# Diagonal scores of a gated linear recurrence: elementwise product summed by ones, in place of four fp32 products

**Trace summary.** The page is one execution under the profiler, slowest core; times in us unless marked ns, Lnnn a source line. Parts: engine busy times, 40 slices in busy tenths (PEclk is TensorE's granted clock), DMA queues, the critical chain, the costliest instruction groups (busy, mean ns, idle before and its releaser), DMA issues.

```text
span 1918.7 us, 22003 instructions
## 1 busy us (share of the span) xinstructions
PE 1906.9 (99%) x9224; PEld 1603.5 (84%) x9224; DVE 1481.1 (77%) x1103; ACT 957.4 (50%) x751; POOL 23.7 (1%) x85
## 2 busy tenths in 40 slices
PE   9999999999999999999999999999999999999998
PEld 8889999988888888888888888888888888888886
DVE  6656788966887787786887877888588687786885
ACT  6444444435554454453553556655346355454453
POOL 1000000000000000000000030000000000000000
PEclk9999999999999999999999999999999999999999
DMA  8655444454476467575484775447557467576582
GB/s 288 197 178 172 152 155 154 138 191 153 141 265 231 148 239 249 186 253 197 175 280 137 251 264 165 153 175 282 181 194 260 134 233 257 171 268 199 187 285 88
DMA packets 216987, 385.12 MB, mean 201 GB/s; under 512 B 6001, under 2 KB 55234, under 8 KB 216642
## 3 DMA queue, kind: packets, MB, share of 16 engines
q1 hardware_dynamic: 216672, 383.29, 58.4%
q10 hardware_dynamic: 226, 0.55, 0.1%
HBM read 381.72 MB, written 2.10 MB: 200 GB/s over the span
## 4 chain that ended last, share of the span: by engine, by line
PE 98%; DVE 1%; ACT 0%; issue 0%; DVEq 0%; POOL 0%; ACTq 0%; POOLq 0%
PE main L1656 39%; PE main L1662 19%; PE aux L1678 9%; PE main L1598 8%; PE aux L1682 5%; PE main L1600 4%; PE main L1678 4%; PE main L1682 2%; PE aux L1605 2%; PE aux L1770 1%; PE main L1705 1%; PE main L1706 1%; PE main L1704 1%; PE main L1690 0%; DVE lo L1024 0%; PE aux L1711 0%
## 5 line engine op out<-in xcount | busy, mean ns | idle before, releaser
L652 ACT CAST hi<-raw 128x2048 fp32r<-128x2048 f32 (+1 forms) x401 | 764.2, 1908 | 730.9 <-PE main L1662 377.7
L1024 DVE TENSOR_TENSOR lo<-raw,hi 128x2048 fp32r<-128x2048 f32 x328 | 746.2, 2289 | 243.8 <-ACT hi L652 243.8
L1656 PE MATMUL main<-hi,act 128*128 128x512 f32 x1712 | 407.7, 390 | 0.0
L1656 PE MATMUL main<-hi,mid 128*128 128x512 f32 x1632 | 389.2, 391 | 0.7 <-DVE mid L1297 0.7
L1656 PEld LDWEIGHTS main<-hi,act 128*128 128x128 f32 x1712 | 320.0, 188 | 66.2 <-DVE act L1329 0.2
L1656 PEld LDWEIGHTS main<-hi,mid 128*128 128x128 f32 x1632 | 304.6, 188 | 64.9 <-DVE mid L1297 2.5
L1598 PE MATMUL main<-act,hi 128*128 128x512 f32 x640 | 226.7, 397 | 0.0
L1015 DVE TENSOR_TENSOR lo<-raw,hi 128x2048 fp32r<-128x2048 f32 x71 | 162.4, 2290 | 73.0 <-ACT hi L652 73.0
L1662 PE MATMUL main<-lo,act 128*128 128x512 f32 x856 | 211.5, 389 | 0.0
L1662 PE MATMUL main<-lo,mid 128*128 128x512 f32 x816 | 201.6, 389 | 0.0
L1662 PEld LDWEIGHTS main<-lo,act 128*128 128x128 f32 x856 | 160.7, 188 | 33.3
(11 more groups left out here) (190 smaller groups left out, 1418.9 us busy)
## 6 DMA issues: line engine op xcount, KB each, us to landing
raw<-in_ffn_w_gate SPq DMA_DIRECT2D x108, 1024.0 KB, 5.3
raw<-in_ffn_w_up SPq DMA_DIRECT2D x88, 1024.0 KB, 7.4
raw<-in_ffn_w_down SPq DMA_DIRECT2D x88, 1024.0 KB, 5.1
raw<-in_ab_w_in SPq DMA_DIRECT2D x55, 1024.0 KB, 5.1
raw<-in_ab_w_out SPq DMA_DIRECT2D x16, 1024.0 KB, 5.0
raw<-in_pool_w SPq DMA_DIRECT2D x4, 1024.0 KB, 5.5
xn<-in_x SPq DMA_DIRECT2D x4, 512.0 KB, 7.9
raw<-in_ab_w_in SPq DMA_DIRECT2D x2, 512.0 KB, 6.1
```

The lines of the kernel that those rows point to most:

```text
L652: return nc.scalar.copy(out_, in_)
L1024: V.tensor_tensor(lo[:, split_at(t), :], src, hi[:, split_at(t), :].bitcast(F32), ALU.subtract).then_inc(lo_ready, 1)
L1656: mm(o2[:, h, :], lhs[:, k0 + n, c, h * P:(h + 1) * P], w_hi, start=(first and c == 0 and n == 0), stop=False)
```

**Timings so far.**

| | us |
|---|---|
| median of three runs | 1919.6 |
| lowest, highest | 1918.92, 1919.97 |
| the profiled execution | 1920.46 |
| its span, first to last instruction | 1918.7 |
| PE busy (matmuls) | 1906.9 |
| PE weight loads busy | 1603.5 |
| DVE busy | 1481.1 |
| ACT busy | 957.4 |
| POOL busy | 23.7 |

**Task.**

```python
f = lower_bound + (1.0 - lower_bound) * jax.nn.sigmoid(fa)
q, log_f, k = silu(qa), log(f), 1.0 - f              # 8 heads of 128 channels
decay = exp(where(causal, g_cum[t] - g_cum[s], -inf))
att = einsum('bhtk,bhtsk,bhsk->bhts', q, decay, k)   # scores of token t with token s <= t
o_intra = einsum('bhts,bhsv->bhtv', att, v)
```

**Modification.** The four fp32 products at L1787 are replaced. DVE multiplies q by k elementwise into `xl[1]` at j = 3, right after q. ACT copies that to `mid[:, 6:8, 0]` as fp32r, after its sigmoid of q. DVE at j = 4, ahead of level 0, writes the remainder to `mid[:, 6:8, 1]`. PE at j = 5 sums over the channels by two products of 512 columns with the matrix of ones, which leaves each token's own score in every row; the multiplication by the identity at j = 5 on DVE stays and now picks it from there. PE waits for `qk_lo`, not for `q_ready`.

```diff
@@ semaphores @@
+        qk_made = sem("qk_made")
+        qk_hi = sem("qk_hi")
+        qk_lo = sem("qk_lo")
@@ ACT, hg_own @@
                 if j == 3:
                     need(sc, divided, p.times(3) + (PAIRS + 2))
                     sigmoid(q, xl[1]).then_inc(q_sig, 1)
+                    need(sc, qk_made, p + 1)
+                    copy(mid[:, 6:8, 0, :], xl[1]).then_inc(qk_hi, 1)
@@ DVE, hg_own @@
                     need(ve, q_sig, p + 1)
                     mul(q, q, xl[1]).then_inc(q_ready, 1)
                     need(ve, q_ready, p + 1)
+                    need(ve, f_ready, p + 1)
+                    mul(xl[1], q, k).then_inc(qk_made, 1)
                 elif j == 5:
@@ DVE, hg_own @@
                 elif j == 4:
                     need(ve, f_ready, p + 1)
                     need(ve, hg_out, p)
+                    need(ve, qk_hi, p + 1)
+                    V.tensor_tensor(mid[:, 6:8, 1, :], xl[1], mid[:, 6:8, 0, :].bitcast(F32), ALU.subtract
+                                    ).then_inc(qk_lo, 1)
+                    need(ve, qk_lo, p + 1)
                     chain.settle()
                     level(p, 0)
                     level(p, 1)
@@ PE, hg_own @@
                 if j == 5:
-                    need(pe, q_ready, p + 1)
+                    need(pe, qk_lo, p + 1)
                     need(pe, hg_rms, p)
                     if p.stride == 0:
                         pe.wait_ge(sb_out, PAIRS)
-                    for h in range(2):
-                        for n in range(2):
-                            ins = mm(aux[:, 3, (2 * h + n) * P:(2 * h + n + 1) * P], k[:, h, n * P:(n + 1) * P],
-                                     q[:, h, n * P:(n + 1) * P], start=True, stop=True)
+                    for c in range(2):
+                        ins = mm(aux[:, 3, :], ones_r[:], mid[:, 6:8, c, :], start=(c == 0), stop=(c == 1))
                     ins.then_inc(diag_done, 1)
```

**Estimate beforehand.** PE, busy 99% of the span, was taken as the bound. Three pairs at 2.06 us (+6.2) less 0.4 in pair 0 gave +5.8 us on the 1919.6 median: 1925.4 us, range 1921.8 to 1927.4.

**Effect.** The kernel needs nearly the same time, 0.28% more.

The changed kernel takes 1923.68 us (median of nine executions, 1922.12 to 1926.05), the kernel before 1919.4 us (nine, 1917.73 to 1919.97). The ratio is 1.0028, with a 95% interval of 1.0020 to 1.0037: slower, by 3.8 to 7.1 us. The forecast was +5.8 us; the medians differ by 4.3 us, and the ratio amounts to 5.4. The profiled execution has a span of 1924.3 us, 5.6 us above that of before.

A forecast was written before the change was run, and what follows sets the result against it.

The forecast's parts named there:

- What PE gains: Sum before level 0: 0.47 us replaces 0.89, gain 0.42 us a pair; kept in pair 0, used up in pairs 1 to 3.
- The chain on DVE and ACT: DVE's L1278 waits for ACT's output copy behind the added copy; level 0 starts at 249.22, not 246.36: 2.86 us late.
- self-wait: DVE waiting for itself, taken as 0.26 us; lateness 2.34 if the two added ones cost nothing.
- the hand-off from ACT to DVE: L1278 on DVE starts 0.04 us after ACT's output copy, at 247.32 after 247.28.
- lateness - 0.90 + 0.10: PE at level 3: DVE's 2.86 less margin 0.90 at the keep of level 1 plus wake-up 0.10 is 2.06 us a pair.
- The restart: PE after a stop: 0.05 us wake-up and some 0.05 for the load not done ahead, taken as 0.10 us.
- some 2.5 us of idle time on PE a pair: Expected in pairs 1 to 3 before the sum, levels 0 and 1 and level 3, ended by DVE; none in pair 0.
- The sum: Whole kernel: +6.2 us for three pairs less 0.4 in pair 0, +5.8 us.
- The clock rival: PE's three stops within 12 us drop the clock once a pair: +5.1 us on top, 1930.5 us; chance 0.04.
- given back later: After the stage PE is the bound to the end, so the loss isn't given back.
- The hidden chain: Added chain fits in PE's margins if DVE is under 0.48 us late: net -1.7 us, 1917.9 us; chance 0.06.
- only DVE's own work counts: ACT's part overlaps; DVE 1.4 to 1.9 us late, PE 0.6 to 1.1 a pair, 1921.0 to 1922.5 us; chance 0.10.

The follow-up runs named there:

- PE's part alone: The kernel before, with the four fp32 products replaced by two 512-column products of the ones, nothing added on DVE or ACT: ratio 0.9990.
- one needless product: The kernel before, with one unused 512-column DVE product ahead of level 0: lateness 0.66 us, costs nothing.
- order on ACT: The changed kernel, with ACT in pairs 1 to 3 copying the finished pair's output first and the product of q and k after it: ratio 1.0009.
- remainder on POOL: The changed kernel with ACT's output copy first, the product's remainder made by POOL and the product kept in the output gate's place: ratio 1.0011.
- three needless products: The kernel before, with three unused 512-column DVE products ahead of level 0: lateness 2.11 us, pairs 1.4 and 1.3 us longer.
- the chain without the sum: The changed kernel with PE's four fp32 products kept, waiting for q only; the split product is made but not used: ratio 1.0028.
- the two kernels without them: The chain without the sum, ratio 1.0028, and the changed kernel with two unused 512-column PE products each ahead of levels 0 and 1, ratio 1.0037.
- a stop of 3.06 us: From the changed kernel with four needless DVE products ahead of level 0: lateness 5.45 us, pairs 1.1 to 2.0 us above 58.97 us.

**Why the prediction was right.**

**What PE gains**, 0.42 us a pair: right (0.43 with PE's part alone, 53.89 us), and so was that it survives in pair 0 only. There the sum and level 0 in the kernel before, then in the changed one, are 0.89 and 0.47 us apart, and no stop follows:

```profile
194.40 1.06 PE L1787 MATMUL aux<-work 128*128 128x128 f32 x8
195.29 1.90 PE L1770 MATMUL aux<-work 128*128 128x64 f32 x16
```

```profile
194.39 0.63 PE L1797 MATMUL aux<-mid,ones_r 128*128 128x512 f32 x2
194.86 1.90 PE L1781 MATMUL aux<-work 128*128 128x64 f32 x16
```

**The chain on DVE and ACT.** The place was right: L1278 held by ACT, 1.43 us where I had said about 1.2. The size was 0.25 us too high, 2.61 against 2.86. The term that was mis-sized is the self-wait: I gave 0.26 to each of three places. Between the product of q and that of q and k it is about 0.03 (two operations in 1.36 us), ahead of the subtraction it is 0.09 and ahead of level 0 0.19. That takes off 0.47, not 0.25. A second term gave 0.22 back: for the hand-off from ACT to DVE I had put 0.04, measured from DVE to ACT. ACT's second copy ends at 245.47 + 1.14 = 246.61 and L1289 starts at 246.87, 0.26 us later. This is also why the gap ended by ACT is 1.43 and not 1.2.

**From lateness to PE.** The step "lateness - 0.90 + 0.10" is the heart of the prediction, and all pairs without a dip fall on it to about 0.1 us (here pairs 1 and 2; pair 3 has its own length before, 54.26 us, and agrees as well):

| kernel | lateness of level 0 | less 0.80 | pair longer than before by |
|---|---|---|---|
| one needless product | 0.66 | below zero | 0.00 |
| order on ACT | 1.19 | 0.39 | 0.40, 0.49 |
| remainder on POOL | 0.38 + 1.03 | 0.61 | 0.61, 0.70 |
| three needless products | 2.11 | 1.31 | 1.41, 1.32 |
| the chain without the sum | 2.61 | 1.81 | 1.91, 1.82 |
| the change, pair 2 | 2.61 | 1.81 | 1.92 |

The restart itself was sized well: in pair 2 PE starts level 3 0.06 us behind the keep, and comes to the next slot after 0.91 us (317.00) where a level took 0.85 before, 0.12 in all against my 0.10. The 0.1 us by which most pairs are longer lies behind level 3: from there to the next level 7 it is 330.91 - 317.00 = 13.91 us, before 272.47 - 258.66 = 13.81. What makes it isn't shown.

The stops before the sum, level 0 and level 1 don't appear in it. Only the last one counts, before level 3. That this was so was argued ahead; the kernel with the old products on PE shows it. I had expected to see some 2.5 us of idle time on PE a pair. The distances bear that out (1.92 longer with 0.42 us less work is 2.34 us of stops), the profile's own count doesn't: 56.24 - 55.00 = 1.24 us in pair 2, since records run to their modelled ends.

**The sum.** By the measured terms, without a dip, 3 x 1.9 - 0.4 = +5.3 us. I had 5.8: in each of three pairs the lateness was 0.25 us too high, and a pair about 0.1 us longer than the rule says. So the pairs without a dip are 56.1 to 56.2 us long, not 56.4.

**The clock rival**, which I gave a chance of 0.04, was half right. The dips are there, though I had taken the gap of 1.21 us at 1201 us as evidence against them. One such gap in a stretch of dense work isn't the same as stops close together. Its price was wrong as well: 1.7 us a dip was forecast, 0.7 was measured (56.9 against 56.2), since the slower matmuls of slot 6 use up time in which PE would have waited before level 3. The profile at 316.09 shows that stop; the pairs with a dip don't have it. With dips and lateness the profiled execution came to +6.7 us behind the stage. That its span of 1924.3 us stands so near the 1924.5 forecast is luck: +1.4 us for two dips that I had left out, against 0.5 for the terms above and 1.1 given back later, which I had excluded.

**The median**, +4.3 us, is below all this; the ratio, +5.4 us, is not, and its interval reaches from 3.8 to 7.1. Part of the spread comes from the start: the third profile of the changed kernel had no stretch at half clock at 10 us and reached level 7 of pair 0 at 215.67 us, the first at 217.71. These 2 us fall on kernels with and without the change (218.15 us for the kernel before, 215.89 for the same with one needless product). The kernel before has also come out at medians of 1918.5 us (26 executions) and 1917.9 (15) beside the experiments, so that a shift of 1 us in the difference is within what its median moves by. That dips cost anything in the median isn't shown: the two kernels without them have 1923.71 and 1924.85 us, the changed kernel 1923.68. What is left can't be split further with these runs.

**The other rivals.** The hidden chain's point of decision was 0.48 us of lateness; the dose of 0.66 with the old products (whose margin is 0.90) cost nothing, which bears out that such a point exists, and that the change, at 2.61, is far beyond it. The case in which only DVE's own work counts is what the order on ACT gives: 0.4 us a pair, less than the 0.6 to 1.1 I had put, since lateness was 1.19.

**What to carry to other kernels.**

A saving on the engine that bounds the kernel is worth its length only if what replaces it stays within the margin of every later hand-over (the time by which an operand is ready before it is taken); read those margins from the timelines of both engines (when the operand was ready, when it was taken) and not from the busy shares. An engine that is half idle can still hold up the busiest one if a wait is put ahead of an older instruction in its queue: ask what stands behind the wait. In this loop only the last and tightest hand-over set the price; the earlier stops were included in it.

**What the runs showed of the hardware.**

- A DVE product with both inputs in SBUF, issued beside a POOL operation of 1.31 us, took 1.46 us in place of 0.43: it ended 0.28 us after POOL did. Here idle POOL wasn't free help for a busy DVE.
- Stops of PE within 3 us (0.22 and 0.49 us before levels 0 and 1 by the matmul rows; the one before the sum shows only as a start 0.24 us behind the matmul ahead of it, in place of 0.12) were followed in 5 of 9 cases by some 3.4 us at the 1.2 GHz level (0.57 over 4 us, 0.97 over the pair), at a price of 0.7 us. With a stop of 3.06 us, 3 of 3 pairs had some 7 us of it (0.94 over 60 us) and were 1.1 to 2.0 us above the rule.
- A self-wait of DVE cost between 0.03 and 0.26 us in the same loop, and DVE started 0.26 us after ACT's copy where ACT had started 0.04 us after DVE's product; what decides it isn't shown.
